# Gated delta rule in a hybrid encoder: in each level of the triangular solve, the other unit's products of w and state move ahead of the solve's first products

## The chip, the cores and the metric

The kernel runs on one core of a Trainium2 chip. TensorE (PE in the rows) multiplies, VectorE (DVE) and ScalarE (ACT) read its results out of PSUM, GpSimd (POOL) does side work, and SyncE (SP) issues transfers. The metric is the device time of one execution in microseconds (us).

## The reference

One encoder layer is applied to two groups of 512 tokens of width 1024: a modulation, a mixer with a gated DeltaNet branch and a neighbourhood attention branch, and a mixture of 16 experts. The change lies in the DeltaNet branch. It has 4 heads, two directions and chunks of 64 tokens:

```
lower = where(strict, beta_i * (k_i . k_j) * decay_ij, 0)          # 64 x 64 for each chunk
sol   = triangular_solve(lower + I, [v * beta, k * beta * exp(g)])  # u and w
def step(S, chunk):                                                 # 8 chunks, one after the other
    v_new = u - w @ S
    o     = (q * exp(g)) @ S + (qk * decay) @ v_new
    S     = S * exp(g_last) + (k * exp(g_last - g)).T @ v_new
```

So each chunk needs an inverse of a unit lower triangular matrix (no chunk waits for another there), and then a scan carries the state S from chunk to chunk.

## The kernel before, in words

The program is a row of phases with a barrier of all engines between them: front (projections), DeltaNet, attention, output, experts. The DeltaNet phase works on 8 units, one for each head and group of tokens. A unit holds both directions (d = 0 and 1) of 8 chunks, stored as 4 tiles of two halves.

The outer loop runs n from 0 to 9. In turn n three units are in work: unit n is **solved**, unit n - 1 is **scanned**, and unit n - 2 is finished (squares, norm, gate). The order of the work on each engine is written out by hand, and each engine runs its own list in that order; engines wait for each other by semaphores.

**The solve** doubles blocks of the inverse in levels 0 to 4. A level is a chain:

- `y` on TensorE: 16 products of `xT` and `inv` (line 1346, in level 4 line 1365). It waits for the `inv` of the level before.
- `inv_turn` on TensorE: 16 products with the identity that turn `inv` (line 1346 with `identc`, in level 4 line 1334).
- `mask_y` on VectorE: the masked copy `xb` of y (line 1678, two instructions; in level 4 line 1682, one).
- `inverse_turned` on ScalarE: the copy `invT` of the turned inverse (line 1548; in level 4 line 1551).
- `upd` on TensorE: 16 products of `invT` and `xb` (line 1394; in level 4 line 1400). It waits for both copies.
- `inverse` on VectorE: `inv` minus the products (line 1690, two instructions).

**The scan** does one chunk of each direction between the pieces of a level, so that its step lv + 1 runs beside level lv:

- `scan_ws` on TensorE: the product of w and the state, one for each direction (line 1432). It waits for the state of the step before.
- `scan_vnew` on VectorE: `vnew` minus that product (line 1656, one instruction for each direction, on 64 partitions).
- `scan_kv` on TensorE (line 1445): the product of keys and `vnew`.
- `scan_state` on VectorE: the new state (line 1670, one instruction for each direction).

In the rows the state is called obT, as is one of the two key buffers, since both lie in the space of that tensor. Further work stands between: on VectorE `mean_square` (line 1634) at the end of level 0, `near_part` (1606) at the end of level 1, `make_xT` (1610) in level 2; on TensorE `gram_k` (1291), `tok_v` (1285), `out_turn` (1280) at the ends of levels 1 to 3, and `out_states` (1462) in level 4, between `scan_ws` and `upd`. The pieces `make_u` (1409) and `make_w` (1422) open a turn.

Of the kernel before, what the change touches and what calls it, by code (L numbers as in the profile page):

```python
# [1077 lines left out]
def phase_deltanet(nc, a, m, ps, conv_dram, early_dram, rows_dram, mats_dram, first):  # L1078
# [11 lines left out]
    with ExitStack() as ctx:  # L1090
# [68 lines left out]
        def chunks(d):  # L1159
            return range(NCHUNK) if d == 0 else range(NCHUNK - 1, -1, -1)  # L1160

        def place(c):

            return c // 2, HALVES[c % 2]
# [23 lines left out]
        with nc.Block() as block:  # L1188
# [86 lines left out]
            def _(pe):  # L1275
# [128 lines left out]
                def make_u(n, d):  # L1404
                    pe.wait_ge(inv_done, n * LV + LV)
                    pe.wait_ge(vb_done, 2 * n + d + 1)
                    for t in range(TPG):
                        for half in HALVES:
                            mm = pe.matmul(ps[half, d, t * P:(t + 1) * P], invT[n % 2][half, d, t, :], vb[d][half, t, :],
                                           start=True, stop=True)  # L1410
                    mm.then_inc(u_ps[d], 1)

                def make_w(n):
                    pe.wait_ge(kbe_done, 2 * n + 2)
                    pe.wait_ge(invT_sb, min((n + 1) * LV + 1, NU * LV))
                    for d in range(2):
                        for t in range(TPG):
                            for turn_over in range(2):
                                for i, half in enumerate(HALVES):
                                    part = HALVES[(i + turn_over) % 2]  # L1420
                                    lo = d * HW + t * CHUNK
                                    mm = pe.matmul(ps[part, 4 + i, lo:lo + CHUNK], kbe[d][half, t, part],
                                                   invT[n % 2][half, d, t, :], start=True, stop=True)
                    mm.then_inc(w_ps, 1)

                def scan_ws(n, i):
                    for d in range(2):
                        t, half = place(chunks(d)[i])
                        pe.wait_ge(state_done[d], n * NC1 + i)
                        if i == 1:  # L1430
                            pe.wait_ge(w_sb, 2 * n + 2)
                        pe.matmul(ps[half, 6 + d, 0:P], wT[:, d, t, half.start // CHUNK, :], state[d][:, i, :],
                                  start=True, stop=True).then_inc(ws_ps[d], 1)
# [16 lines left out]
                def out_states(n, own, begin):  # L1450
                    if begin:
                        pe.wait_ge(qeT_done, 2 * n + 2)
                        if n >= 1:
                            pe.wait_ge(on_done, n)
                    for d in range(2):
                        pe.wait_ge(state_done[d], n * NC1 + (NCHUNK // 2 + 1 if begin else NC1))
                    for t in own:
                        for d in range(2):
                            for c in (2 * t, 2 * t + 1):
                                if chunks(d)[0] != c:  # L1460
                                    half = place(c)[1]
                                    mm = pe.matmul(ps[half, 3, t * P:(t + 1) * P], qeT[n % 2][d][:, t, half], state[d][:, chunks(d).index(c), :],
                                                   start=begin and t == own[0] and d == 0, stop=False, skip_group_check=True)
                    return mm
# [14 lines left out]
                for n in range(NU + 2):  # L1479
                    solve, scan, tail = n < NU, 1 <= n <= NU, n >= 2  # L1480
                    if scan:
                        make_u(n - 1, 0)
                    if tail:
                        scan_kv(n - 2, 6)
                    if scan:
                        make_u(n - 1, 1)
                    if tail:
                        scan_ws(n - 2, 7)
                    if scan:
                        make_w(n - 1)  # L1490
                    if tail:
                        out_states(n - 2, (0, 3), False).then_inc(read_ps, 1)
                    if scan:
                        scan_kv(n - 1, 0)
                    if solve:
                        y(n, 0)
                    if tail:
                        out_chunks(n - 2, (0, 3), True).then_inc(o_ps, 1)
                    if scan:
                        scan_ws(n - 1, 1)  # L1500
                    if solve:
                        upd(n, 0)
                        tok_k(n)
                    if scan:
                        scan_kv(n - 1, 1)
                    for lv in range(1, LV):
                        if solve:
                            y(n, lv)
                            inv_turn(n, lv)
                        if scan:  # L1510
                            scan_ws(n - 1, lv + 1)
                            if lv == 4:
                                out_states(n - 1, (1, 2), True)
                        if solve:
                            upd(n, lv)
                        if scan:
                            scan_kv(n - 1, lv + 1)
                        if lv == 1 and n + 1 < NU:
                            gram_k(n + 1)
                        if lv == 2 and solve:  # L1520
                            tok_v(n)
                        if lv == 3 and tail:
                            out_turn(n - 2)
                        if lv == 4:
                            if n + 1 < NU:
                                inv_turn(n + 1, 0)
                            if solve:
                                gram_q(n)
                            if scan:
                                out_chunks(n - 1, (1, 2), False)  # L1530
                                scan_ws(n - 1, 6)
# [68 lines left out]
            def _(dve):  # L1600
# [51 lines left out]
                def scan_vnew(n, i):  # L1652
                    for d in range(2):
                        t, half = place(chunks(d)[i])
                        dve.wait_ge(ws_ps[d], n * NC1 + i)
                        dve.tensor_tensor(vnew[n % 2][d][half, t, :], vnew[n % 2][d][half, t, :], ps[half, 6 + d, 0:P],
                                          ALU.subtract).then_inc(vnew_done[d], 1)
# [39 lines left out]
                for n in range(NU + 2):  # L1697
                    solve, scan, tail = n < NU, 1 <= n <= NU, n >= 2
                    if scan:
                        keep_u(n - 1, 0)  # L1700
                    if tail:
                        scan_state(n - 2, 6)
                    if scan:
                        keep_u(n - 1, 1)
                    if tail:
                        scan_vnew(n - 2, 7)
                    if scan:
                        scan_state(n - 1, 0)
                    if solve:
                        mask_y(n, 0)  # L1710
                    if scan:
                        scan_vnew(n - 1, 1)
                    if solve:
                        inverse(n, 0)
                    if scan:
                        scan_state(n - 1, 1)
                    if tail:
                        mean_square(n - 2)
                    for lv in range(1, LV):
                        if solve:  # L1720
                            mask_y(n, lv)
                        if scan:
                            scan_vnew(n - 1, lv + 1)
                        if lv == 2 and n + 1 < NU:
                            make_xT(n + 1)
                        if solve:
                            inverse(n, lv)
                        if scan:
                            scan_state(n - 1, lv + 1)
                        if lv == 1 and n + 1 < NU:  # L1730
                            near_part(n + 1)
                        if lv == 2 and tail:
                            normed_out(n - 2)
                        if lv == 3 and tail:
                            gated_out(n - 2)
                    if scan:
                        scan_vnew(n - 1, 6)
                    if solve:
                        make_qk(n)
# [1328 lines left out]
```

## Time and profile before

| | before |
|---|---|
| time, median of 3 executions | 2280.1 us (2274.51, 2280.1, 2282.44) |
| the profiled execution, its own time | 2273.12 us |
| its span in the profile | 2271.4 us |
| granted TensorE clock, mean over the span | 0.966 |
| busy over the span: PE, DVE, ACT, POOL | 93%, 68%, 51%, 18% |
| DeltaNet phase: first and last product on TensorE | 427.4 us, 680.4 us |

The three executions spread over 0.35%. The profiled one is the shortest of the four. Its time is 1.7 us more than its span. The shares are those of the whole program, in which the experts take the second half; the change lies in a stretch of some 250 us that ends with a barrier.

### The profile page before, as it was taken

The page shows a single profiled execution, that of the slowest core. Times are in us where ns is not written, and L with a number is a line of the kernel's source. Part 1 is how long each engine was busy: PE and PEld are TensorE (multiplying, and loading weights), DVE is VectorE, ACT ScalarE, POOL GpSimd, SP SyncE. Part 2 cuts the span into 40 slices and gives each one's busy share as a digit, 9 for nine tenths or more (in the row PEclk, how much of TensorE's full clock was granted, in tenths as well). Part 3 has the DMA queues.
Part 4 walks back from the last instruction along what each step waited for, and adds up shares of the span by engine and source line. Part 5 has one row for each costly group of instructions (what it writes and reads, how often), then busy time and mean ns, then how long its engine had stood idle before and what let it go on. Part 6 is the DMA issues. An engine that isn't in the chain of part 4 may idle for free. (4 is left out here: it accounts for less than half of the span.)

```text
span 2271.4 us, 39244 instructions
## 1 busy us (share of the span) xinstructions
PE 2122.9 (93%) x15176; PEld 1727.6 (76%) x15176; DVE 1549.4 (68%) x1736; ACT 1162.3 (51%) x1319; POOL 407.4 (18%) x344
## 2 busy tenths in 40 slices
PE   5999997788979999999869999999999999999997
PEld 2777786676767888778748888888888888888885
DVE  5555433366754444634288889898889898889897
ACT  5233221322323333522156777776777776777775
POOL 5100032223311000004310111110111111111101
PEclk9999998899989999999879999999999999999998
DMA  8545478422214321653389999999999999999997
GB/s 308 167 145 162 133 163 184 127 82 77 87 48 135 103 84 66 228 190 116 117 304 363 388 387 384 385 383 388 390 381 385 381 379 389 389 383 385 382 379 280
DMA packets 296737, 579.64 MB, mean 255 GB/s; under 512 B 36936, under 2 KB 91533, under 8 KB 293549
## 3 DMA queue, kind: packets, MB, share of 16 engines
q1 hardware_dynamic: 287261, 552.29, 68.6%
q0 software_dynamic: 4752, 17.30, 2.9%
q10 hardware_dynamic: 4608, 8.39, 1.0%
q8 instruction: 86, 1.41, 0.2%
q14 instruction: 30, 0.25, 0.0%
HBM read 527.46 MB, written 50.48 MB: 254 GB/s over the span
## 5 line engine op out<-in xcount | busy, mean ns | idle before, releaser
L2764 PE MATMUL ps<-whigh,xeT 128*128 128x512 f32 x2048 | 656.0, 394 | 1.5 <-DVE xeT L2936 1.5
L2944 DVE TENSOR_TENSOR wlow<-hT,whigh 128x2048 fp32r<-128x2048 f32 x192 | 432.1, 2285 | 62.7 <-ACT whigh L2868 62.7
L2764 PEld LDWEIGHTS ps<-whigh,xeT 128*128 128x128 f32 x2048 | 385.4, 188 | 80.6 <-issue 1.9
L2764 PE MATMUL ps<-wlow,xeT 128*128 128x512 f32 x1024 | 399.4, 390 | 0.0
L2868 ACT ACTIVATE whigh<-hT 128x2048 fp32r<-128x2048 f32 x192 | 358.7, 1912 | 10.4 <-PE ps L2764 10.4
L2764 PE MATMUL ps<-whigh,hidT 128*128 128x512 f32 x1024 | 328.1, 391 | 0.0
L2944 DVE TENSOR_TENSOR wlow<-oaT,whigh 128x2048 fp32r<-128x2048 f32 x96 | 216.8, 2287 | 41.6 <-ACT whigh L2868 41.6
L2944 DVE TENSOR_TENSOR wlow<-obT,whigh 128x2048 fp32r<-128x2048 f32 x96 | 218.0, 2285 | 21.2 <-ACT whigh L2868 21.2
L2764 PEld LDWEIGHTS ps<-whigh,hidT 128*128 128x128 f32 x1024 | 192.2, 188 | 40.7
L2764 PEld LDWEIGHTS ps<-wlow,xeT 128*128 128x128 f32 x1024 | 193.0, 188 | 37.9
L635 PE MATMUL ps<-h_high,w_high 128*128 128x512 f32 x448 | 182.3, 407 | 22.2 <-ACT out_t L771 16.6
L2764 PE MATMUL ps<-wlow,hidT 128*128 128x512 f32 x512 | 199.4, 390 | 0.0
L2868 ACT ACTIVATE whigh<-oaT 128x2048 fp32r<-128x2048 f32 x96 | 181.8, 1913 | 33.7 <-PE ps L2764 17.3
L2868 ACT ACTIVATE whigh<-obT 128x2048 fp32r<-128x2048 f32 x96 | 182.1, 1914 | 0.0
L636 PE MATMUL ps<-h_low,w_high 128*128 128x512 f32 x448 | 178.6, 399 | 0.0
L637 PE MATMUL ps<-h_high,w_low 128*128 128x512 f32 x448 | 178.6, 399 | 0.0
L2740 POOL DMA_INDIRECT x_dram<-ye,tok_s x15 | 42.9, 2858 | 740.2 <-DVE ye L2987 740.2
L2874 ACT ACTIVATE sg<-ps 128x512 f32<-128x512 f32 x64 | 38.3, 598 | 201.6 <-PE ps L2764 201.6
L635 PEld LDWEIGHTS ps<-h_high,w_high 128*128 128x128 f32 x448 | 86.9, 194 | 52.6 <-issue 27.5
L2764 PEld LDWEIGHTS ps<-wlow,hidT 128*128 128x128 f32 x512 | 96.2, 188 | 19.3
L1896 PE MATMUL ps<-h_high,ghi 128*128 128x512 f32 x256 | 101.7, 397 | 0.0
L637 PEld LDWEIGHTS ps<-h_high,w_low 128*128 128x128 f32 x448 | 86.6, 193 | 18.7
(339 smaller groups left out, 3241.1 us busy)
## 6 DMA issues: line engine op xcount, KB each, us to landing
hT<-in_w_down SPq DMA_DIRECT2D x66, 1024.0 KB, 9.8
obT<-in_w_up SPq DMA_DIRECT2D x64, 1024.0 KB, 9.9
hT<-in_w_up SPq DMA_DIRECT2D x64, 1024.0 KB, 7.6
hT<-in_w_gate SPq DMA_DIRECT2D x62, 1024.0 KB, 10.6
oaT<-in_w_down SPq DMA_DIRECT2D x62, 1024.0 KB, 8.1
oaT<-in_w_gate SPq DMA_DIRECT2D x34, 1024.0 KB, 10.0
obT<-in_w_gate SPq DMA_DIRECT2D x32, 1024.0 KB, 8.0
oaT<-in_w_ada SPq DMA_DIRECT2D x20, 1024.0 KB, 8.2
```

The lines of the kernel that those rows point to most:

```text
L635: pe.matmul(ps[:, u % 4, :], whi[tile % 3][:, k, :], hh[:, k, cols], start=(k == 0), stop=False)
L636: pe.matmul(ps[:, u % 4, :], whi[tile % 3][:, k, :], hl[:, k, cols], start=False, stop=False)
L637: mm = pe.matmul(ps[:, u % 4, :], wlo[tile % 3][:, k, :], hh[:, k, cols], start=False, stop=(k == KD - 1))
L1896: mm = pe.matmul(ps[:, u % 2, :], w, x, start=(r == 0), stop=(r == TERMS - 1))
L2740: pool.indirect_dma_start(out=x2_dram[:, :], out_offset=bass.IndirectOffsetOnAxis(ap=tok_s[:, 0:1], axis=0), in_=ye[:, :], in_offset=None, ...
L2764: mm = pe.matmul(out, lhs[x], rhs[y], start=start and i == 0, stop=stop and i == 2)
L2868: act.activation(whigh[(FIRST + x) % PART_SLOTS][:, :], raw[slot], ACT.Copy).then_inc(high_done, 1)
L2874: act.activation(sg[:, n % 2, :], ps[:, 2 * (n % 2), :], ACT.Silu).then_inc(silu_done, 1)
L2944: dve.tensor_tensor(wlow[slot][:, :], raw[(FIRST + x) % RAW_SLOTS], whigh[slot][:, :].bitcast(F32), ALU.subtract).then_inc(low_done, 1)
```

## The change

In each of the levels 1 to 4, on TensorE `scan_ws` goes from behind `inv_turn` to ahead of `y`, and on VectorE `scan_vnew` goes from behind `mask_y` to ahead of it. In level 4 `out_states` stays between `inv_turn` and `upd`. Nothing is added or removed, no buffer and no wait's condition changes, and only turns in which both a solve and a scan run (n = 1 to 7) have another order.

```
                     for lv in range(1, LV):
+                        if scan:
+                            scan_ws(n - 1, lv + 1)
                         if solve:
                             y(n, lv)
                             inv_turn(n, lv)
-                        if scan:
-                            scan_ws(n - 1, lv + 1)
-                            if lv == 4:
-                                out_states(n - 1, (1, 2), True)
+                        if scan and lv == 4:
+                            out_states(n - 1, (1, 2), True)
                         if solve:
                             upd(n, lv)
                         if scan:
...
                     for lv in range(1, LV):
+                        if scan:
+                            scan_vnew(n - 1, lv + 1)
                         if solve:
                             mask_y(n, lv)
-                        if scan:
-                            scan_vnew(n - 1, lv + 1)
                         if lv == 2 and n + 1 < NU:
                             make_xT(n + 1)
```

On TensorE, level 1 of the turn n = 3, as a difference (obT,wT is the product of state and w; inv,xTd is `y`; identc,inv is `inv_turn`; xb,invT is `upd`; vnew,obT is `scan_kv`):

```order
 L1285 MATMUL ps<-ident,cqkv 128x128 x4
 L1445 MATMUL ps<-vnew,obT 64x128 x4
+L1432 MATMUL ps<-obT,wT 64x128 x2
 L1346 MATMUL ps<-inv,xTd 64x64 x16
 L1346 MATMUL ps<-identc,inv 64x64 x16
-L1432 MATMUL ps<-obT,wT 64x128 x2
 L1394 MATMUL ps<-xb,invT 64x64 x16
```

The two products of w and state went from directly ahead of `upd` to directly ahead of `y`, whose 16 products now stand behind them in the same queue.

On TensorE, level 4 of the same turn, where `y` is line 1365, `inv_turn` line 1334, `out_states` line 1462 and `upd` line 1400:

```order
 L1280 MATMUL ps<-ident,hT 128x128 x4
+L1432 MATMUL ps<-obT,wT 64x128 x2
 L1365 MATMUL ps<-inv,xTd 64x64 x16
 L1334 MATMUL ps<-identc,inv 64x64 x16
-L1432 MATMUL ps<-obT,wT 64x128 x2
 L1462 MATMUL ps<-obT,qeT 128x128 x8
 L1400 MATMUL ps<-invT,xb 64x64 x16
```

The same move; `out_states` now follows `inv_turn` at once.

On VectorE, the end of level 1 and level 2 of a turn (inv<-inv is `inverse`, obT<-obT is `scan_state`, inv<-ps,oaT is `near_part`, xb is `mask_y`, vnew is `scan_vnew`, xTd is `make_xT`):

```order
 L1690 TENSOR_TENSOR inv<-inv,ps 128x2x2x64 x2
 L1670 SCALAR_TENSOR_TENSOR obT<-obT,tab,ps 128x128 x2
 L1606 TENSOR_TENSOR inv<-ps,oaT 128x512
-L1678 TENSOR_TENSOR xb<-ps,levelmask 128x2x2x64 x2
-L1656 TENSOR_TENSOR vnew<-vnew,ps 64x128 x2
+L1656 TENSOR_TENSOR vnew<-vnew,ps 64x128 x2
+L1678 TENSOR_TENSOR xb<-ps,levelmask 128x2x2x64 x2
 L1610 TENSOR_TENSOR xTd<-ps,oaT 128x512
```

The subtraction and the mask changed places; what stands ahead of the two and behind them is as it was.

## Rows read from the trace of the kernel before

**Rows 1.** Timeline at the start of the attention phase: start, us, engine, line, operation, idle before.

```profile
682.39 0.69 PE L1917 MATMUL ps<-cqkv 64*128 64x192 f32 x2 [2.01 <-PEq L1743]
```

**Rows 2.** Timeline of all engines, turn n = 3, level 2.

```profile
525.32 0.75 DVE L1690 TENSOR_TENSOR inv<-inv,ps 128x256 f32<-128x256 f32 x2 [0.30 <-PE ps L1394]
...
525.99 0.60 DVE L1670 SCALAR_TENSOR_TENSOR obT<-obT,tab,ps 128x128 f32<-128x128 f32 x2
...
526.15 0.69 PE L1346 MATMUL ps<-inv,xTd 64*64 64x64 f32 x32
526.50 0.68 DVE L1606 TENSOR_TENSOR inv<-ps,oaT 128x512 f32<-128x512 f32 x1
...
527.11 0.75 DVE L1678 TENSOR_TENSOR xb<-ps,levelmask 128x256 f32<-128x256 f32 x2
...
527.38 0.66 ACT L1548 ACTIVATE invT<-ps 128x256 f32<-128x256 f32 x2 [3.14 <-PE ps L1346]
527.88 0.60 DVE L1656 TENSOR_TENSOR vnew<-vnew,ps 64x128 f32<-64x128 f32 x2
...
528.18 0.69 PE L1394 MATMUL ps<-xb,invT 64*64 64x64 f32 x32 [0.50 <-ACT invT L1548]
...
529.01 0.73 DVE L1690 TENSOR_TENSOR inv<-inv,ps 128x256 f32<-128x256 f32 x2
```

**Rows 3.** The same timeline, level 1.

```profile
522.35 0.69 PE L1346 MATMUL ps<-inv,xTd 64*64 64x64 f32 x32
522.49 0.61 DVE L1670 SCALAR_TENSOR_TENSOR obT<-obT,tab,ps 128x128 f32<-128x128 f32 x2 [0.19 <-PE ps L1445]
...
523.01 0.83 DVE L1634 SCALAR_TENSOR_TENSOR mso<-ssqo,epsq 128x4 f32<-128x4 f32 x1
...
524.55 0.69 PE L1394 MATMUL ps<-xb,invT 64*64 64x64 f32 x32 [0.67 <-DVE xb L1678]
```

**Rows 4.** The same timeline, levels 3 and 4.

```profile
529.67 0.59 DVE L1670 SCALAR_TENSOR_TENSOR obT<-obT,tab,ps 128x128 f32<-128x128 f32 x2
...
529.80 0.69 PE L1346 MATMUL ps<-inv,xTd 64*64 64x64 f32 x32
...
533.25 0.60 DVE L1670 SCALAR_TENSOR_TENSOR obT<-obT,tab,ps 128x128 f32<-128x128 f32 x2
...
533.39 1.15 PE L1365 MATMUL ps<-inv,xTd 64*64 64x64 f32 x32
...
535.40 0.44 PE L1432 MATMUL ps<-obT,wT 128*64 128x128 f32 x4
...
535.67 1.04 PE L1462 MATMUL ps<-obT,qeT 128*64 128x128 f32 x16
```

**Rows 5.** Timeline where the product of w and state waits: start of turn 2, then turn 8.

```profile
479.92 0.60 DVE L1670 SCALAR_TENSOR_TENSOR obT<-obT,tab,ps 128x128 f32<-128x128 f32 x2
480.31 0.69 PE L1432 MATMUL ps<-obT,wT 128*64 128x128 f32 x4 [0.15 <-DVE obT L1670]
...
480.93 1.16 PE L1422 MATMUL ps<-invT,obT 64*64 64x64 f32 x64
...
658.18 0.61 DVE L1670 SCALAR_TENSOR_TENSOR obT<-obT,tab,ps 128x128 f32<-128x128 f32 x2 [0.64 <-PE ps L1445]
658.58 0.69 PE L1432 MATMUL ps<-obT,wT 128*64 128x128 f32 x4 [0.44 <-DVE obT L1670]
```

**Rows 6.** Timeline, the two longest idle times of TensorE within turns 1 to 7.

```profile
486.40 0.27 PE L1346 MATMUL ps<-inv,xTd 64*64 64x64 f32 x1 [2.66 <-issue]
...
517.71 0.59 PE L1346 MATMUL ps<-inv,xTd 64*64 64x64 f32 x11 [2.29 <-issue]
```

**Rows 7.** Stretches: length, busy time (instructions) of each engine, granted clock, DMA.

```profile
435.17:440.13 4.96, 4.09 (x113) 3.70 (x112) 1.51 (x4) 1.25 (x3) 2.05 (x2) 0.50 0.01 3
444.55:448.13 3.58, 1.85 (x96) 1.61 (x96) 1.51 (x4) 2.59 (x10) 2.21 (x2) 1.00 0.39 132
661.00:671.00 10.00, 8.57 (x72) 6.18 (x70) 4.80 (x14) 0.00 (x0) 0.00 (x0) 0.50 0.00 0
```

More of the change, by code:

```diff
@@ L1506, in _ @@
                     for lv in range(1, LV):
+                        if scan:
+                            scan_ws(n - 1, lv + 1)
                         if solve:
@@ L1509, in _ @@
                             inv_turn(n, lv)
[L1510 to L1513, printed above, removed]
+                        if scan and lv == 4:
+                            out_states(n - 1, (1, 2), True)
                         if solve:
@@ L1719, in _ @@
                     for lv in range(1, LV):
+                        if scan:
+                            scan_vnew(n - 1, lv + 1)
                         if solve:
                             mask_y(n, lv)
-                        if scan:
-                            scan_vnew(n - 1, lv + 1)
                         if lv == 2 and n + 1 < NU:
```

## The prediction

> **What bounds the stretch.** I read the page first, for where the DeltaNet phase lies and that it is no stretch of dense matmuls, then the timeline around its end. The first product of the attention phase waits for TensorE's own sequencer at the barrier [rows 1], and no engine runs ahead of that barrier. So whatever the phase loses is lost to the program.
>
> Then I read the timeline of one level with all engines side by side. Level 2 of turn 3 shows the ring that sets the period [rows 2]: `inverse` ends on VectorE at 525.32 + 0.75 = 526.07, `y` starts 0.08 us later at 526.15, the turned inverse is copied by ScalarE until 527.38 + 0.66 = 528.04, `upd` starts at 528.18 and its row says that it waited 0.50 us for that copy, and the next `inverse` starts at 529.01. The mask had ended at 527.86, earlier than ScalarE's copy. The reader should see two things. First, `y` starts as soon as `inverse` ends; the state update runs on VectorE from 525.99 to 526.59, beside `y`, and costs the ring nothing. Second, from `y` to `upd` the ring runs through `inv_turn` and ScalarE, 528.18 - 526.15 = 2.03 us, and not through the mask.
>
> **The change, part by part.** Nothing is added or removed, so the sum is one of waits.
>
> *`scan_ws` ahead of `y`.* VectorE's list still has `inverse`, then `scan_state`. The product of w and state needs that state, so it can start only behind the state update that follows `inverse`. `y` needs only `inverse`, but now stands behind a waiting product in TensorE's list, and `inv_turn` and `upd` stand behind `y`. The state update, until now covered by `y`, enters the ring, and so do the two products of w and state.
>
> How long after the end of the state update can the group behind `scan_ws` start? The trace has the same situation at the start of turn 2 [rows 5]: the state update ends at 479.92 + 0.60 = 480.52, `scan_ws` waits for it, and `make_w`, which reads no state, starts behind it at 480.93. That is 0.41 us, with the first direction's product begun before the second direction's state is there, as it will be here. I take 0.41. From below: 0.06 from the end of `inverse` to the start of `y` in level 3 (529.01 + 0.73 = 529.74 to 529.80 [rows 2, 4]) and half of the 0.27 by which the two directions' products hold back `out_states` in level 4 (535.40 to 535.67 [rows 4]), together 0.19. From above: in turn 8 the state ends at 658.18 + 0.61 = 658.79 and the last product of w and state at 658.58 + 0.69 = 659.27, 0.48 us [rows 5].
>
> So `y` starts at the state's end + 0.41, by level of turn 3:
>
> - level 1: 522.49 + 0.61 + 0.41 = 523.51, until now 522.35: 1.16 later [rows 3]
> - level 2: 525.99 + 0.60 + 0.41 = 527.00, until now 526.15: 0.85 later [rows 2]
> - level 3: 529.67 + 0.59 + 0.41 = 530.67, until now 529.80: 0.87 later [rows 4]
> - level 4: 533.25 + 0.60 + 0.41 = 534.26, until now 533.39: 0.87 later [rows 4]
>
> Not all of that reaches the next `inverse`. In level 1 `upd` was held by the mask until 524.55, 2.20 us behind `y` instead of 2.03 [rows 3]; with the later `y` it comes at 523.51 + 2.03 = 525.54, so 0.99 later. In level 2 the next `inverse` came 529.01 - 528.18 = 0.83 behind `upd`, as `make_xT` still ran on VectorE; level 1 has 525.32 - 524.55 = 0.77 there [rows 2, 3]. With `upd` at 527.00 + 2.03 = 529.03 that hold goes, and `inverse` starts at 529.80, 0.79 later. In level 3 all 0.87 goes through. In level 4 TensorE itself is busy from `y` to `upd` (`inv_turn`, `scan_ws`, `out_states`), and `scan_ws` leaves that row: 0.87 - 0.27 = 0.60.
>
> A turn is then 0.99 + 0.79 + 0.87 + 0.60 = 3.25 us longer, and seven turns (n = 1 to 7) 22.8 us. With the bounds 0.19 and 0.48 in place of 0.41, over 28 levels, it is 22.8 - 6.2 = 16.6 and 22.8 + 2.0 = 24.8.
>
> *`scan_vnew` ahead of the mask.* I cost it at nothing. In level 2 VectorE has `near_part` until 526.50 + 0.68 = 527.18, then `scan_vnew` for 0.60 until 527.78, while `y` runs from 527.00 to 527.69, then the mask for 0.75 until 528.53 [rows 2]. `upd` waits for ScalarE until 529.03 anyway, so 0.5 us are to spare. In level 1 `mean_square` ends at 523.01 + 0.83 = 523.84 [rows 3], the subtraction at 524.44, the mask at 525.19, against `upd` at 525.54: 0.35 to spare. If that cover were gone, each level would lose what the mask then lacks, at most the subtraction's own 0.60. An earlier `vnew` brings nothing: `scan_kv`, its reader, stands behind `upd` on TensorE before and after.
>
> *What is queued elsewhere.* The ScalarE copies shift with `inv_turn`. SyncE's loads wait for pieces of these levels and move with them; they are for the next unit, most of a turn ahead. GpSimd's factors keep their distance of several levels to their readers.
>
> **The sum.** The profiled execution took 2273.1 us; 22.8 more is 2295.9. The median of the three runs shown is 2280.1, which gives 2302.9. With the profiled one counted in, the median of four is 2277.3, which gives 2300.1. I predict 2301 us, 0.9% above the median shown. A difference under about 0.3% (7 us) can't be told from no change here.
>
> **The rivals.**
>
> *TensorE's clock falls in the levels.* In the new order TensorE idles twice in each level, at the state and at ScalarE's copy. Turn 0, which has no scan, shows a level at either clock, from one `y` to the next: 4.96 us at a granted 0.50 (1.2 GHz) and 3.58 us at 1.00 (2.4 GHz) [rows 7], so a lower clock costs up to 1.4 us a level, 39 us over 28 levels, and the time would be near 2340. For it: in turn 8, where TensorE has only the scan and waits at each step, the clock stood at 0.50 from 661 to 671 [rows 7]. Against it: in turn 0 TensorE was busy 1.85 of 3.58 us, less than it will be with the scan's products in each level, and the clock stood at 1.00. The Trainium skill, in TensorE: Matmul & The Clock Gate, section A second HAM failure mode: psum-queue depth-cycling, tells of a kernel whose frequent short idle times between groups of matmuls made the clock swing between its two levels; by that rule this rival's 2340 would hold, by the trace's turn 0 my 2301. The two rows disagree with each other here, so it keeps a small chance: 0.06.
>
> *Part is swallowed by waits that are there anyway.* In turns 2 and 3 TensorE stood 2.66 and 2.29 us in the middle of `y` of level 0, with no engine named (marked "issue") [rows 6]. I read them as waits for instructions, some of which a slower list could hide. If both vanish, and with them the slower products behind them that I put at as much again, some 10 us come back: 2291. Against it: the code is as long as before, and the two stand outside the changed levels. 0.10.
>
> *No slower: `y` passes the waiting product.* If TensorE took `y` out of its queue while the product of w and state waits, the ring would be as before, and level 4 would even be shorter by the 0.27 of `scan_ws`, in seven turns 1.9 us: about 2278, no change. It decides from the point where `y` starts less than about 0.1 us behind `inverse`. Against it stands `make_w` behind the waiting `scan_ws` in turn 2 [rows 5], which needs no state and did not pass. 0.04.
>
> **How the numbers follow.** The forecast, with 16.6 to 24.8 us over runs of 2273 to 2282, spans 2290 to 2307 and has 0.80. To leave out no more than 2 in 10, the range takes in most of the second rival and a little of the first: 2287 to 2312. Slower by over 0.3% are the forecast and the first two rivals (0.96, less a little for a swallowing that goes further): 0.95. The third rival is within 0.3%: 0.03 for the same, 0.02 for faster.
>
> **What would show it.** After the change `y` of levels 1 to 4 should start some 0.4 us behind the end of the state update, not 0.05 to 0.1 behind `inverse`; `y` to `upd` should stay at 2.03 in levels 1 to 3, with ScalarE's copy named as what `upd` waits for; the idle time at the products of w and state should be put down to the state; in level 4 `out_states` should come 0.27 sooner behind `y`; a turn should be about 3.2 us longer and the clock within the levels 1.00. I am wrong if `y` to `upd` grows (the mask is late), if the distance of 0.41 is another, or if the clock falls.

## The result and the profile after

The changed kernel took 2296.89 us in the median of 3 executions (2296.74 to 2297.64), against 2280.1 us (2274.51 to 2282.44): a ratio of 1.0088 with a 95% interval of 1.0066 to 1.0109 (the two medians alone are 1.0074 apart), so it is slower, by about 0.9%. Its profiled execution took 2296.74 us with a span of 2295.0, against 2273.12 and 2271.4: 23.6 us more.

The timeline of turn 3, levels 1 and 2, is to be laid beside [rows 2, 3] (start, us, engine, line, operation, idle before):

```profile
526.01 0.61 DVE L1670 SCALAR_TENSOR_TENSOR obT<-obT,tab,ps 128x128 f32<-128x128 f32 x2 [0.20 <-PE ps L1445]
...
526.41 0.69 PE L1432 MATMUL ps<-obT,wT 128*64 128x128 f32 x4 [0.45 <-DVE obT L1670]
526.53 0.82 DVE L1634 SCALAR_TENSOR_TENSOR mso<-ssqo,epsq 128x4 f32<-128x4 f32 x1
527.03 0.70 PE L1346 MATMUL ps<-inv,xTd 64*64 64x64 f32 x32
...
527.90 0.76 DVE L1678 TENSOR_TENSOR xb<-ps,levelmask 128x256 f32<-128x256 f32 x2
...
529.06 0.70 PE L1394 MATMUL ps<-xb,invT 64*64 64x64 f32 x32 [0.87 <-ACT invT L1548]
...
529.81 0.76 DVE L1690 TENSOR_TENSOR inv<-inv,ps 128x256 f32<-128x256 f32 x2 [1.16 <-PE ps L1394]
...
530.48 0.60 DVE L1670 SCALAR_TENSOR_TENSOR obT<-obT,tab,ps 128x128 f32<-128x128 f32 x2
530.88 0.69 PE L1432 MATMUL ps<-obT,wT 128*64 128x128 f32 x4 [0.29 <-DVE obT L1670]
...
531.50 0.69 PE L1346 MATMUL ps<-inv,xTd 64*64 64x64 f32 x32
531.72 0.60 DVE L1656 TENSOR_TENSOR vnew<-vnew,ps 64x128 f32<-64x128 f32 x2
...
532.26 0.76 DVE L1678 TENSOR_TENSOR xb<-ps,levelmask 128x256 f32<-128x256 f32 x2
532.73 0.66 ACT L1548 ACTIVATE invT<-ps 128x256 f32<-128x256 f32 x2 [3.81 <-PE ps L1346]
...
533.53 0.70 PE L1394 MATMUL ps<-xb,invT 64*64 64x64 f32 x32 [0.87 <-ACT invT L1548]
...
534.28 0.75 DVE L1690 TENSOR_TENSOR inv<-inv,ps 128x256 f32<-128x256 f32 x2 [0.67 <-PE ps L1394]
```

In level 2 `inverse` ends at 529.81 + 0.76 = 530.57. `y` used to start 0.08 us behind it; now it starts at 531.50, 0.93 behind it and 0.42 behind the end of the state's update (531.08). From `y` to `upd` it is 2.03 us as before, and `upd` still names ScalarE's copy. The mask ended at 533.02, half a microsecond ahead of `upd`. Level 4 of the same turn, to be laid beside [rows 4]:

```profile
538.75 0.75 DVE L1690 TENSOR_TENSOR inv<-inv,ps 128x256 f32<-128x256 f32 x2 [1.26 <-PE ps L1394]
...
539.42 0.60 DVE L1670 SCALAR_TENSOR_TENSOR obT<-obT,tab,ps 128x128 f32<-128x128 f32 x2
539.82 0.69 PE L1432 MATMUL ps<-obT,wT 128*64 128x128 f32 x4 [0.21 <-DVE obT L1670]
...
540.44 1.15 PE L1365 MATMUL ps<-inv,xTd 64*64 64x64 f32 x32
...
542.45 1.09 PE L1462 MATMUL ps<-obT,qeT 128*64 128x128 f32 x16
...
543.48 0.97 PE L1400 MATMUL ps<-invT,xb 64*64 64x64 f32 x26
```

`out_states` comes 2.01 behind `y` instead of 2.28, and `upd` 3.04 instead of 3.25; the `upd` of before stood here, with its `y` at 533.39:

```profile
536.64 0.97 PE L1400 MATMUL ps<-invT,xb 64*64 64x64 f32 x26
```

The whole of an undisturbed turn, turn 6, cut at the level 4 `inverse` of turns 5 and 6, first before and then after (length, busy time of PE, PEld (TensorE's weight loads), DVE, ACT, POOL, granted clock, DMA):

```profile
594.50:621.05 26.55, 24.61 (x772) 20.44 (x766) 19.63 (x54) 8.56 (x28) 8.77 (x8) 1.00 0.25 82
```

```profile
609.85:639.72 29.87, 25.78 (x772) 21.07 (x766) 19.93 (x54) 8.56 (x28) 8.77 (x8) 1.00 0.23 76
```

The same instructions at the same clock take 3.32 us more; on VectorE 0.30 of it is busy time, the rest is idle. TensorE counts 1.17 us more as busy, mostly since the two products of w and state, of which the first now begins before the second one's state is there, last 0.69 instead of 0.44 in each level; the wait of the first shows in the list of waits (engine, line, released by: total us, times, longest), over the whole DeltaNet phase, before and after:

```profile
PE ps L1432 <- DVE obT L1670: 2.2, 7, 0.4
```

```profile
PE ps L1432 <- DVE obT L1670: 12.1, 33, 0.9
```

### The profile page after: what moved, and what is told of

The parts are those of the page before. It is cut to its first block and busy times, and to the rows that moved or that the text cites. A ratio compares the mean times of both kernels' runs of the same rounds, so it can differ in the third digit from the quotient of the medians.

```text
span 2295.0 us, 39244 instructions
## 1 busy us (share of the span) xinstructions
PE 2130.5 (93%) x15176; PEld 1733.3 (76%) x15176; DVE 1551.0 (68%) x1736; ACT 1161.8 (51%) x1319; POOL 405.7 (18%) x344
## 5 line engine op out<-in xcount | busy, mean ns | idle before, releaser
L635 PE MATMUL ps<-h_high,w_high 128*128 128x512 f32 x448 | 181.6, 405 | 23.6 <-ACT out_t L771 18.3
```

The costliest lines, as they stand in the source:

```text
L635: pe.matmul(ps[:, u % 4, :], whi[tile % 3][:, k, :], hh[:, k, cols], start=(k == 0), stop=False)
```

## The experiments

All were timed in rounds against the kernel before; the ratios are to it.

**TensorE's half alone.**

```
 for lv in range(1, LV):                 # TensorE
+    scan_ws(n - 1, lv + 1)
     y(n, lv); inv_turn(n, lv)
-    scan_ws(n - 1, lv + 1)
...
```

> Only TensorE's half of the change: the product of w and state ahead of y; on VectorE the subtraction stays behind the mask. My theory (the state's update enters the ring, since y now stands behind a product that waits for it): the whole price is here. y starts 0.41 us behind the end of the state's update, y to upd stays at 2.03 in levels 1 to 3, and the time is that of the full change within 1.5 us, about 23 us over the profiled 2273. Rival (the mask, which now waits for the subtraction, carries part of the price): clearly less than the full change, by 5 us or more.

Measured: 1.0092 (1.0075 to 1.0109), profiled 2297.17 us, that is 0.4 us from the full change. Level 2 of its turn 7:

```profile
657.52 0.60 DVE L1670 SCALAR_TENSOR_TENSOR obT<-obT,tab,ps 128x128 f32<-128x128 f32 x2
657.91 0.69 PE L1432 MATMUL ps<-obT,wT 128*64 128x128 f32 x4 [0.90 <-DVE obT L1670]
...
658.53 0.69 PE L1346 MATMUL ps<-inv,xTd 64*64 64x64 f32 x32
...
659.30 0.76 DVE L1678 TENSOR_TENSOR xb<-ps,levelmask 128x256 f32<-128x256 f32 x2 [1.18 <-PE ps L1346]
```

`y` again starts 0.41 behind the state, and `y` to `upd` is again 2.03. Once TensorE's order is the new one, the time is the same with the mask first or second on VectorE, so the whole price of the change is there with TensorE's half alone.

**VectorE's half alone.** The subtraction ahead of the mask, `scan_ws` where it was.

```
 for lv in range(1, LV):                 # VectorE
+    scan_vnew(n - 1, lv + 1)
     mask_y(n, lv)
-    scan_vnew(n - 1, lv + 1)
```

> Only VectorE's half: the subtraction ahead of the mask, while the product of w and state stays behind inv_turn. My theory: y is untouched (0.05 to 0.08 behind inverse), but the mask now waits for a product that starts 1.1 us behind y, so it ends about 2.8 us behind y and upd waits for the mask instead of ScalarE's copy, at about 2.97 behind y in levels 1 to 3. By level 0.77, 0.88, 0.94 and 0.66, in seven turns some 23 us, by another wait than the full change (range 18 to 26). Rival (VectorE has time to spare and its order costs nothing): no change, 2273 to 2282.

Measured: 1.009 (1.007 to 1.0111), profiled 2293.1 us, 20.0 over before. Level 2 of its turn 7:

```profile
655.06 0.69 PE L1346 MATMUL ps<-inv,xTd 64*64 64x64 f32 x32 [0.65 <-DVE inv L1690]
...
656.15 0.44 PE L1432 MATMUL ps<-obT,wT 128*64 128x128 f32 x4
656.29 0.66 ACT L1548 ACTIVATE invT<-ps 128x256 f32<-128x256 f32 x2 [3.92 <-PE ps L1346]
656.62 0.60 DVE L1656 TENSOR_TENSOR vnew<-vnew,ps 64x128 f32<-64x128 f32 x2 [1.10 <-PE ps L1432]
657.15 0.74 DVE L1678 TENSOR_TENSOR xb<-ps,levelmask 128x256 f32<-128x256 f32 x2
657.94 0.69 PE L1394 MATMUL ps<-xb,invT 64*64 64x64 f32 x32 [1.35 <-DVE xb L1678]
```

`y` to `upd` is 2.88 us here (3.00 in levels 1 and 3), and `upd` names the mask. So either half alone costs about the same (20.0 and 24.1 us on the profiled executions) by a different wait, and the two together cost it once: with `scan_ws` early, the subtraction has its input, and its place ahead of the mask is free.

**The whole scan step early.** The full change, and `scan_kv` ahead of `upd`, `scan_state` ahead of `inverse`.

```
     y(n, lv); inv_turn(n, lv)           # TensorE
+    scan_kv(n - 1, lv + 1)
     upd(n, lv)
-    scan_kv(n - 1, lv + 1)
...
+    scan_state(n - 1, lv + 1)           # VectorE
     inverse(n, lv)
-    scan_state(n - 1, lv + 1)
```

> The full change, and besides it scan_kv ahead of upd and scan_state ahead of inverse in levels 1 to 4, so that the state of the next step is there before inverse ends (only in level 1 does the product still wait for a state behind inverse). My theory (the price is the wait for the state, not the place of the product): in levels 2 to 4 y starts 0.05 to 0.1 behind inverse again; level 1 keeps its 1.0, level 2 loses about 0.25 because VectorE is then full; some 1.2 us a turn, 9 us over before, 14 under the full change, about 2282. Rival (the products themselves, 0.27 to 0.37 in each level, cost their time ahead of y wherever they stand): at least 7 us more than that, 2289 or above.

Measured: 1.0038 (1.0022 to 1.0055), profiled 2280.73 us, 7.6 over before and 16 under the full change. Levels 3 and 4 of its turn 6:

```profile
617.12 0.59 DVE L1670 SCALAR_TENSOR_TENSOR obT<-obT,tab,ps 128x128 f32<-128x128 f32 x2
...
617.63 0.74 DVE L1690 TENSOR_TENSOR inv<-inv,ps 128x256 f32<-128x256 f32 x2
617.99 0.44 PE L1432 MATMUL ps<-obT,wT 128*64 128x128 f32 x4
...
618.42 0.69 PE L1346 MATMUL ps<-inv,xTd 64*64 64x64 f32 x32
...
621.21 0.75 DVE L1690 TENSOR_TENSOR inv<-inv,ps 128x256 f32<-128x256 f32 x2 [0.42 <-PE ps L1394]
621.44 0.63 PE L1280 MATMUL ps<-ident,hT 128*128 128x128 f32 x4 [0.29 <-issue]
622.00 0.44 PE L1432 MATMUL ps<-obT,wT 128*64 128x128 f32 x4
...
622.37 1.15 PE L1365 MATMUL ps<-inv,xTd 64*64 64x64 f32 x32
```

In level 3 `scan_ws` still stands ahead of `y`, but its state is there; it runs while `inverse` runs, and `y` starts 0.05 behind `inverse`, as it does in level 2. There the place costs nothing, and the wait was the price. In level 4 I had expected the same and missed: `out_turn` (line 1280) holds TensorE until `inverse` ends (621.96), the products start only then, and `y` comes 0.41 behind it. That is the products' own time, so in this level the rival is right.

**`scan_ws` between `y` and `inv_turn`,** VectorE as before.

```
     y(n, lv)                            # TensorE
+    scan_ws(n - 1, lv + 1)
     inv_turn(n, lv)
-    scan_ws(n - 1, lv + 1)
```

> The product of w and state between y and inv_turn, VectorE as before the change. My theory of the ring (inverse, y, inv_turn, ScalarE's copy, upd): y is not delayed, inv_turn starts 0.41 behind the state's end instead of 0.52 behind y, that is 0.35 later in levels 2 to 4 and 0.64 in level 1; upd follows ScalarE's copy. By level 0.47, 0.28, 0.35 and 0.08, in seven turns 8 us over before: about 2281 on the profiled 2273. Rival (any product that waits for the state costs the ring the whole of its wait): 20 us or more. Other rival (only y matters, the mask sets upd): no change.

Measured: 1.0055 (1.0037 to 1.0073), about 12.5 us; profiled 2287.77. More than the 8 I expected and less than the 20 of the rival; the other rival, no change, is out too. Level 3 of its turn 7:

```profile
653.08 0.60 DVE L1671 SCALAR_TENSOR_TENSOR obT<-obT,tab,ps 128x128 f32<-128x128 f32 x2
...
653.22 0.69 PE L1346 MATMUL ps<-inv,xTd 64*64 64x64 f32 x32
...
653.85 0.44 PE L1432 MATMUL ps<-obT,wT 128*64 128x128 f32 x4
...
654.22 0.70 PE L1346 MATMUL ps<-identc,inv 64*64 64x64 f32 x32
...
655.78 0.69 PE L1394 MATMUL ps<-xb,invT 64*64 64x64 f32 x32 [0.87 <-ACT invT L1549]
```

Here the products don't wait: the state is there at 653.68 (its row ends then), and they start at 653.85, when `y` lets go of TensorE. `inv_turn` then comes 1.00 behind `y` (before the change, in turn 3, level 2: 526.67 against 526.15, 0.52), and `upd` 2.56 instead of 2.03. My 0.35 was worked out from the state's wait alone; the products' own passage (0.37, and 0.11 until `y` is through) takes its place, 0.53 in levels 1 to 3 and 0.30 in level 4.

**Two trims of the kernel before,** where its rows show the ring (the chain from `inverse` to `inverse`) held from outside.

```
+    mean_square(n - 2)                  # VectorE, end of level 0
     scan_state(n - 1, 1)
-    mean_square(n - 2)
...
     scan_ws(n - 1, lv + 1)              # TensorE
+    if lv == 3:
+        out_states_early(n - 1)         # 3 of the 8 products of out_states
```

> Not the change, but the kernel before with two trims where its rows show the ring held by something outside it: mean_square goes ahead of the state's update of step 1 (in level 1 it held the mask, so that upd came 2.20 behind y instead of 2.03), and the first three of the eight products of out_states go from level 4, where TensorE is busy from y to upd, into level 3, where TensorE idles 0.5 us ahead of upd. If the ring is as I read it: 0.17 in six turns and up to 0.37 in seven, about 3.5 us faster than before (0.15%), y to upd 2.03 in level 1 and about 2.9 in level 4. Rival (level 3's upd or mean_square's new place gives it back): no difference, level 3 longer by what level 4 is shorter.

Measured over 5 rounds: 0.9982 (0.9972 to 0.9992), median 2271.78 against 2276.68 in the same rounds. It is the fastest of the kernels. Its turn 6, levels 1 and 4:

```profile
601.58 0.16 DVE L1645 SCALAR_TENSOR_TENSOR mso<-ssqo,epsq 128x4 f32<-128x4 f32 x1
601.72 0.69 PE L1346 MATMUL ps<-inv,xTd 64*64 64x64 f32 x32
...
603.75 0.69 PE L1394 MATMUL ps<-xb,invT 64*64 64x64 f32 x32 [0.50 <-ACT invT L1559]
...
612.58 1.15 PE L1365 MATMUL ps<-inv,xTd 64*64 64x64 f32 x32
...
614.87 0.82 PE L1471 MATMUL ps<-obT,qeT 128*64 128x128 f32 x10
...
615.62 0.97 PE L1400 MATMUL ps<-invT,xb 64*64 64x64 f32 x26
```

`upd` comes 2.03 behind `y` in level 1 (it was 2.20) and 3.04 in level 4 (it was 3.25, and I had said 2.9: the five products of `out_states` that stay still take 0.75 us up to `upd`, where the eight took 0.97). Level 3 keeps its 2.03, so it does not give the gain back. These rows account for 6 x 0.17 + 7 x 0.21 = 2.5 us; the ratio's 4 us has that inside its interval. The two trims were not timed apart.

## Why the prediction was right, and which steps were off

- *`y` starts 0.41 behind the state.* The rows show 0.41 to 0.42 in 27 of the 28 levels; the upper bound of 0.48 and the lower of 0.19 were not needed. The other one (level 4 of turn 1, 0.68) ran at half clock. `y` never passed the waiting product, so the third rival is out.
- *`y` to `upd` keeps 2.03, and the mask has time to spare.* It does in 18 of 21 of the levels 1 to 3; the other three are in turn 1 (2.04 to 2.35). It holds with TensorE's half alone too; with VectorE's half alone the mask becomes the bound, and `upd` comes 2.88 to 3.01 behind `y`. So the order on VectorE was worth nothing only because `scan_ws` had moved as well.
- *By level 0.99, 0.79, 0.87 and 0.60.* From one `inverse` to the next, turn 3 gives 0.98, 0.78, 0.90 and 0.66 (level 2: 529.81 to 534.28, 4.47 us, against 3.69 in [rows 2]). In level 4 I took off 0.27 for `scan_ws`; `upd` gained 0.21 against `y`. An undisturbed turn (turn 6) was 3.32 us longer, not 3.25.
- *Seven turns, 22.8 us, 2295.9 on the profiled execution's own time.* The profiled execution after has 2296.74. That it comes so close is partly luck: executions of before spread over 2271 to 2282, and the profiled one is a short one. On 2277 us the ratio's interval is 15 to 25 us, with 20 in its middle. The step that missed was the choice of 2301: I weighed in the median of three, 2280.1. The 17 executions of before in the last comparison have a median of 2276.68, about halfway between that and the profiled 2273.12, and 22.8 on it gives 2299.5; so the choice of where to start accounts for part of the miss, and the rest lies within the spread.
- *Rival: the clock falls in the levels.* It did so once, where the forecast had the clock at 1.00 throughout. In turn 1, level 4, the clock stood at 0.50 for 6.8 us, behind a stretch of level 3 in which TensorE was busy 1.62 of 3.40 us and also stopped for 0.69 us with no engine named:

```profile
470.60:474.00 3.40, 1.62 (x72) 1.13 (x63) 1.16 (x4) 1.69 (x6) 0.50 (x1) 1.00 0.39 157
474.00:477.40 3.40, 2.74 (x38) 2.42 (x40) 1.43 (x6) 0.00 (x0) 0.00 (x0) 0.50 0.03 8
```

`y` to `upd` took 5.43 us there instead of 3.04. In the changed levels of the other turns the clock stayed at 1.00, and with TensorE's half alone, which has the same order on TensorE, it stood at 1.00 in that place too. With VectorE's half alone, which has the order of before on TensorE, it fell in the same level: 0.50 from 473 to 476 us, and `y` to `upd` 5.12 us instead of 3.74. So the runs do not lay the drop to the new order on TensorE, and what brings it on stays open.
- *Rival: waits for instructions swallow a part.* Most of them moved and did not go away: turn 2's 2.66 us are gone, turn 3's 2.29 are 2.44 now, and turn 4 has one of 3.13 where it had 2.04. From the level 4 `inverse` of turn 0 to that of turn 7 it is 195.34 us before and 218.17 after, 22.8 more; seven undisturbed turns would be 23.2. That the sum comes out to within half a microsecond is luck. Turn by turn, cut at the level 4 `inverse`, the growth is anything but even: turn 1 goes from 23.21 to 30.21 us (7.00 more, with the half clock in it), and turn 2 from 31.71 to 29.86 (1.85 less, as its stop is gone). So in turn 2 the rival came true, and the fallen clock in turn 1 and a longer stop in turn 4 gave about as much back. That these stops are waits for instructions was not tested.

## What to carry to other kernels

In an in-order queue a piece that waits lends its wait to all that stand behind it: before moving it forward, look at what it waits for, and whether that is made beside the work it would now hold up. Here the state's update was free only because `y` covered it. Moving `scan_ws` and `scan_vnew` early without the rest of the loop that makes the state cost 23.6 us here; with the whole loop moved early it cost 7.6, still a loss. The products' own passage through the engine was free only where the engine was idle.

## What the runs showed of the hardware

`mean_square`, on 128x4 elements, took 0.83 us in turn 3 [rows 3] and 0.16 us in the trimmed kernel. GpSimd's row beside the long one:

```profile
522.77 2.06 POOL L1228 TENSOR_TENSOR obT<-kt,tab 128x512 f32<-128x512 f32 x2 [21.13 <-ACT kt L1540]
```

`mean_square` started 0.24 us behind the first of these two GpSimd multiplications (2.06 us together, so 1.03 each) and ended at 523.84, when by that the first of them ended (523.80). In all six turns of the kernel before in which it stands so it took 0.82 or 0.83 us. In the trimmed kernel it is over before GpSimd starts, and took 0.15 or 0.16 in all eight turns; in turn 8 of the kernel before, with GpSimd idle, it took 0.16 as well. The Trainium skill, in SBUF — State Buffer, section SBUF: two separate sides, says that the port pair that VectorE and GpSimd share is locked for a whole instruction, and that a VectorE instruction with two SBUF inputs needs it against a GpSimd one that reads SBUF. These rows agree: `mean_square` reads two small tensors from SBUF, GpSimd's multiplication reads its inputs there too, and `mean_square`'s neighbours on VectorE, which have one input in PSUM, keep their lengths. No run here changed the inputs alone, so the cause is read from the rows, not shown by an experiment.
